# Second attention: rotated heads transposed before the last query projections, gate products before the first weights, router row and constant at its end

## What was changed

The rotated heads' transposes on PE, and ScalarE's copies of them, move ahead of the two `qa2` projections and their copies. The second attention takes its first 12 gate products before the transposes of its first unit, as the first attention does already; the other 116 are spread over units 0 to 13. The router row moves from before unit 0 to unit 14, the router constant to unit 15. The row waits for the last gate copy in both attentions. The gate products no longer wait for the constant.

```diff
--- before.py
+++ after.py
@@ -497,8 +497,6 @@
 
         def gate_share(n, i, units):
 
-            if n == 2:
-                return 128 * (i + 1) // units - 128 * i // units
             left, last = 128 - GATES_FIRST, units - 2
             return left * min(i + 1, last) // last - left * min(i, last) // last
 
@@ -968,8 +966,7 @@
 
                 wr, nr, sh = routers[n]
                 pe.wait_ge(madeV, nth(madeV, ("shift", n)))
-                if n == 1:
-                    pe.wait_ge(emptied, nth(emptied, ("gate", 7)))
+                pe.wait_ge(emptied, nth(emptied, ("gate", 8 * n - 1)))
                 for k in range(KD):
                     last = mm(ps[0:1, 7, 0:nr], sh[:, k:k + 1], wr[:, k, :], start=k == 0, stop=k == KD - 1)
                 last.then_inc(filled, mark(filled, ("router row", n)))
@@ -1011,9 +1008,7 @@
                     group, m, k = i // (2 * KD), i // KD % 2, i % KD
                     if i % (2 * KD) == 0:
                         gate_at[1] = weights(pe, gate_keys[group])
-                        if group == 8:
-                            pe.wait_ge(madeV, nth(madeV, ("constant", 2)))
-                        elif group > 0:
+                        if group % 8 > 0:
                             pe.wait_ge(emptied, nth(emptied, ("gate", group - 1)))
                     last = mm(ps[:, 7, m * T:(m + 1) * T], gate_at[1][:, k, m * P:(m + 1) * P], hT[:, k, 0:T], start=k == 0, stop=k == KD - 1)
                     if i % (2 * KD) == 2 * KD - 1:
@@ -1025,17 +1020,14 @@
 
                 scores(n, 0, units[0])
                 scores(n, 1, units[1])
-                if n == 1:
-                    gate_products(GATES_FIRST)
-                else:
-                    router_row(n)
+                gate_products(GATES_FIRST)
                 turned(n, 0, units[0])
                 for i, u in enumerate(units):
                     if i + 2 < len(units):
                         scores(n, i + 2, units[i + 2])
-                    if n == 1 and i == len(units) - 2:
+                    if i == len(units) - 2:
                         router_row(n)
-                    if i == (len(units) - 1 if n == 1 else 0):
+                    if i == len(units) - 1:
                         router_constant(n)
                     gate_products(gate_share(n, i, len(units)))
                     if i + 1 < len(units):
@@ -1475,12 +1467,6 @@
                     fill2([(lambda b, x=x: ps[:, b, x * 256:(x + 1) * 256],
                             lambda k, x=x, h=h: hT[:, k, (2 * h + x) * P:(2 * h + x + 1) * P], lambda k: w[:, k, :]) for x in range(2)])
                 freeing()
-            for c in range(2):
-                w = weights(pe, ("qa2", c))
-                fill2([(lambda b, m=m: ps[:, b, m * T:(m + 1) * T], lambda k, m=m: w[:, k, m * P:(m + 1) * P],
-                        lambda k: hT[:, k, 0:T]) for m in range(2)])
-                freeing()
-
             pe.wait_ge(madeV, nth(madeV, "rope"))
             for tt in range(TT):
                 for m in range(4):
@@ -1492,6 +1478,13 @@
             for kb in range(4):
                 last = transpose(ps[:, 7, kb * P:(kb + 1) * P], kt1[:, kb, :])
             last.then_inc(filled, mark(filled, "kbT"))
+
+            for c in range(2):
+                w = weights(pe, ("qa2", c))
+                fill2([(lambda b, m=m: ps[:, b, m * T:(m + 1) * T], lambda k, m=m: w[:, k, m * P:(m + 1) * P],
+                        lambda k: hT[:, k, 0:T]) for m in range(2)])
+                freeing()
+
             pe.wait_ge(emptied, nth(emptied, "kbT"))
             pe.wait_ge(emptied, nth(emptied, ("p2", turn2[0] - 1)))
             attention(2, units2)
@@ -1909,8 +1901,6 @@
             for c in range(2):
                 for h in range(2):
                     take2(lambda b: copy(vN[:, 2 * h:2 * h + 2, c * 256:(c + 1) * 256], two(b)))
-            for c in range(2):
-                take2(lambda b: copy(qaT[:, 2 * c:2 * c + 2, :], two(b), 0.125))
             act_.wait_ge(filled, nth(filled, "qbT"))
             for n in range(2):
                 last = copy(qbT[:, 2 * n:2 * n + 2, :], two(ps[:, 4 + n, :]), 0.125)
@@ -1919,6 +1909,8 @@
             copy(kbT[64:128, 1, :], ps[64:128, 6, :])
             copy(kbT[64:128, 0, :], ps[64:128, 7, :])
             copy(kbT[0:64, 1, :], ps[0:64, 7, :]).then_inc(emptied, mark(emptied, "kbT"))
+            for c in range(2):
+                take2(lambda b: copy(qaT[:, 2 * c:2 * c + 2, :], two(b), 0.125))
             attention(2, units2)
             sigmoids("gates2")
             for c in range(4):
@@ -2141,17 +2133,13 @@
             def attention(n, units):
                 maxima(n, 0, units[0])
                 maxima(n, 1, units[1])
-                if n == 2:
-                    router_row(n)
                 normalise(n, 0, units[0])
-                if n == 2:
-                    router_constant(n)
                 for i, u in enumerate(units):
                     if i + 1 < len(units):
                         normalise(n, i + 1, units[i + 1])
-                    if n == 1 and i == len(units) - 2:
+                    if i == len(units) - 2:
                         router_row(n)
-                    if n == 1 and i == len(units) - 1:
+                    if i == len(units) - 1:
                         router_constant(n)
                     if n == 2 and i == 6:
                         bias(1)
```

## The computation

```python
k_a, v_a, k_b, v_b, q_a, q_b, g_a, g_b = split_cols(h @ w_in, IN_SPLITS)
...
o_a = neighbourhood_attention(to_heads(q_a, NA_HEADS) * scale, to_heads(k_a, NA_HEADS),
                              to_heads(v_a, NA_HEADS), k_ca, v_ca, rpb)
qb = axial_rope(rmsnorm(to_heads(q_b, GQA_HEADS), g_qn), row, col) * scale
kb = axial_rope(rmsnorm(to_heads(k_b, GQA_KV_HEADS), g_kn), row, col)
k_all = jnp.concatenate([kb, k_cb], axis=1)
v_all = jnp.concatenate([to_heads(v_b, GQA_KV_HEADS), v_cb], axis=1)
o_b = blocked_gqa(qb.reshape(B, S, GQA_KV_HEADS, G, HEAD_DIM), k_all, v_all)
y = (jax.nn.sigmoid(g_a) * (o_a @ w_out_a) + jax.nn.sigmoid(g_b) * (o_b @ w_out_b)) @ w_o
x = x + gt1 * rmsnorm(y, g_post_mix)
h2 = rmsnorm(x, g_pre_ffn) * (1 + sc2) + sh2
x = x + gt2 * rmsnorm(moe_ffn(h2, w_router, b_router, w_gu, b_gu, w_dn, b_dn), g_post_ffn)
```

## Where the time went without the edit

| | |
|---|---|
| median of 3 runs | 1959.06 us (1958.43 to 1960.88) |
| the profiled execution | 1958.97 us, its span 1957.4 us |
| mean granted TensorE clock | 0.976 |
| TensorE (PE) busy | 1777.1 us, 91% |
| VectorE (DVE) busy | 564.1 us, 29% |
| ScalarE (ACT) busy | 394.2 us, 20% |
| DMA | 626.69 MB, mean 320 GB/s |
| chain that ended last | PE 58%, DMA 34%, DVE 3%, issue 3%, ACT 2% |

### One profiled run, no edit

How to read it: one execution, slowest core, us unless ns; L and a number is a source line. 1 busy time by engine, 2 the same in 40 slices (tenths; PEclk the granted TensorE clock), 3 DMA queues, 4 the chain that set the end, 5 groups by cost and what they waited for, 6 DMA issues and landing times.

```text
span 1957.4 us, 26971 instructions
## 1 busy us (share of the span) xinstructions
PE 1777.1 (91%) x10656; PEld 981.4 (50%) x10657; DVE 564.1 (29%) x1279; ACT 394.2 (20%) x908; POOL 49.4 (3%) x111
## 2 busy tenths in 40 slices
PE   7999999986687899999989999899898999989987
PEld 4766778764454668678733333333333333333332
DVE  4685331221121346442421111111111111111112
ACT  3244551120111411442301111011110111100111
POOL 0040000000000002000000000000000000000000
PEclk9999999998898999999999999999998999999999
DMA  9977113349999648214556999999999799999996
GB/s 397 419 268 298 66 65 125 119 194 413 425 425 422 266 154 346 87 44 137 232 234 256 428 428 428 428 428 428 427 428 428 291 428 428 428 428 428 428 427 282
DMA packets 59256, 626.69 MB, mean 320 GB/s; under 512 B 7136, under 2 KB 11232, under 8 KB 16832
## 3 DMA queue, kind: packets, MB, share of 16 engines
q1 hardware_dynamic: 53440, 603.24, 74.6%
q0 software_dynamic: 5456, 21.11, 2.9%
q10 hardware_dynamic: 272, 1.05, 0.1%
HBM read 624.32 MB, written 1.05 MB: 319 GB/s over the span
## 4 chain that ended last, share of the span: by engine, by line
PE 58%; DMA 34%; DVE 3%; issue 3%; ACT 2%; DVEq 1%; SPq 0%; ACTq 0%
PE ps L512 55%; DMA ring<-in_w_gu_dram 27%; DMA ring<-in_moe_w_gate_dram 4%; PE ps L680 2%; DMA ring<-in_w_dn_dram 1%; DMA ring<-in_moe_w_down_dram 1%; ACT arena L1550 1%; DMA hN<-in_x_dram 1%; ACT arena L1718 0%; DVE stat L2117 0%; DVEq L1992 0%; DVE arena L2134 0%; SPq L537 0%; DVE hN L2007 0%; DVE rstd L1963 0%
## 5 line engine op out<-in xcount | busy, mean ns | idle before, releaser
L512 PE MATMUL ps<-ring,arena 128*64 128x512 f32 (+2 forms) x4288 | 721.7, 553 | 95.4 <-DMA ring<-in_w_gu_dram 48.5
L512 PEld LDWEIGHTS ps<-ring,arena 128*64 128x64 f32 (+1 forms) x4288 | 236.6, 129 | 528.3 <-issue 409.4
L512 PE MATMUL ps<-arena 128*32 128x256 f32 (+13 forms) x2434 | 385.7, 456 | 45.4 <-issue 19.2
L512 PEld LDWEIGHTS ps<-arena 128*64 128x64 f32 (+8 forms) x2434 | 172.8, 147 | 231.5 <-issue 161.0
L512 PE MATMUL ps<-hT,ring 128*128 128x256 f32 (+1 forms) x960 | 234.5, 399 | 4.0 <-ACT hT L1550 1.6
L512 PEld LDWEIGHTS ps<-hT,ring 128*128 128x128 f32 x960 | 178.5, 190 | 58.7 <-issue 35.6
L2383 DVE TENSOR_SCALAR arena<-ps 128x512 f32<-128x512 f32 (+1 forms) x34 | 23.0, 676 | 514.7 <-PE ps L512 514.7
L1550 ACT ACTIVATE arena<-ps 128x512 f32<-128x512 f32 (+4 forms) x189 | 103.5, 571 | 284.3 <-PE ps L512 152.4
L1813 ACT ACTIVATE arena<-ps,mod,gain 128x128 f32<-128x128 f32 x176 | 66.1, 458 | 420.5 <-PE ps L512 420.5
L1825 ACT ACTIVATE arena<-arena 128x512 f32<-128x512 f32 (+1 forms) x44 | 25.3, 575 | 571.6 <-DVE arena L2383 383.1
L512 PEld LDWEIGHTS ps<-arena,hN 128*128 128x128 f32 x896 | 105.0, 194 | 31.5 <-issue 17.0
(11 more groups left out here) (313 smaller groups left out, 939.8 us busy)
## 6 DMA issues: line engine op xcount, KB each, us to landing
ring<-in_w_gu_dram SPq DMA_DIRECT2D x96, 2048.0 KB, 25.5
ring<-in_w_dn_dram SPq DMA_DIRECT2D x64, 2048.0 KB, 21.4
arena<-in_w_gu_dram SPq DMA_DIRECT2D x32, 2048.0 KB, 27.3
ring<-dense_dram SPq DMA_DIRECT2D x56, 1024.0 KB, 7.4
ring<-in_moe_w_up_dram SPq DMA_DIRECT2D x16, 2048.0 KB, 17.5
ring<-in_moe_w_down_dram SPq DMA_DIRECT2D x16, 2048.0 KB, 16.0
ring<-in_ada_w_dram SPq DMA_DIRECT2D x24, 1024.0 KB, 18.9
ring<-in_moe_w_gate_dram SPq DMA_DIRECT2D x8, 2048.0 KB, 21.4
```

Source lines behind the costliest of these rows:

```text
L512: ins = nc.tensor.matmul(*a, start=start, stop=stop, **k)
```

## Measured

New time over old: 1.0087, so slower.

| | median | runs | ratio to the kernel before, 95% interval |
|---|---|---|---|
| before | 1959.48 us | 1958.43 to 1960.88 (4) | |
| changed | 1976.64 us | 1975.42 to 1979.3 (4) | 1.0087 [1.0071, 1.0103] |

The change makes the kernel 17 us slower, where 7.4 us of gain were forecast. The profiled execution took 1975.42 us, its span 1973.8 us.

What follows compares the result with a forecast made beforehand. PE bounds steady units, but entry waits (2.46, 2.86, 0.38 us) and 3.0 us of lower clock make 8.7 us; 8.7 - 0.8 - 0.3 = 7.6, taken as 7.4, gives 1951.7 us, range 1949.3 to 1955.3.

Steps and rivals of the forecast that it cites:

- The copies of the transposes run under the last projections, and the scores then wait under 1 us.: Attention entry: ScalarE copies under 14 us of PE projections; scores then wait 0.60 us plus about 0.2, instead of 2.46.
- Twelve products take 5.5 us and close the wait for the first weights; no product waits for the router constant.: Attention entry: 12 gate products cover 5.4 us from scores to normalised weights, closing waits of 2.86 and 0.38 us.
- The clock stays up with under 1 us of idle time.: Attention entry: granted clock no longer falls to 0.59 and 0.60, saving 3.0 us, lost if it still falls.
- "The router work and the gate products only move.": Second attention: router work (1.5 us) and gate products change place only; no cost was put on this.
- The last two units, left without gate products, cost up to 0.3 us.: Units 14 and 15: weights ready in time, values after 1.5 us of other PE work; cost up to 0.3 us.
- What the attention gives or takes goes through to the end.: Experts after the attention: weight stream waits for slots PE frees, so starts equally earlier; 7.4 us kept to the end.
- its strongest way to a slower kernel: Last units and merge: 4 us of PE waits, lower clock costing another 6 us, 1961 us; slower given 0.02.

## Looking back

### Why the prediction was wrong

**The main cause.** The change takes 12 gate products ahead of the first weights and deals out the others in shares of 8 or 9 to the units of the attention. A gate group is 16 products summed in a PSUM bank, and all eight groups use the same bank. So from there on seven groups end inside a unit's share instead of at its edge, and the next group's first product stands right behind on PE and must wait for ScalarE to empty the bank. It waited 16.4 us in seven places. With 16 products first and nothing else altered the kernel took 1949.99 us, where the kernel before took 1961.55 us on the same chip: 10.6 us less by the ratio, instead of 17 us more. With nothing but the borders shifted by 4 products in the kernel before, it took 1981.71 us, 20.4 us more. Both directions point to the place of the borders: without the moved transposes and router work the loss is there, with them and without the borders inside shares it is gone.

**Why each wait was so long.** The copy of the bank stood in ScalarE's program behind the exponentials of the unit two on, which need VectorE's maximum of scores made only moments earlier. With the copy put ahead of them each wait fell to 0.78 us, and the changed kernel to 1960.21 us. In the kernel before a group ended with a unit's share; the same copy then ran while PE turned and multiplied for some 3 us, and its place in the queue cost nothing.

**The sum.** From the first scores to the merge the attention grew from 113.8 to 133.1 us: 13.3 us more waiting (17.1 against 3.9, the removed waits ahead of the first weights and for the router constant already taken off) and 6.0 us more busy time for the same 722 matmul records. Of these 6.0 us some 5 are the clock, which was lower behind four of the seven waits (8.0 us, against 3.0 us at the entry of the kernel before); about 1 us goes with the waits themselves, as records that no longer follow each other at once overlap less (1.8 us in the kernel with the copy put ahead, at a clock of 1.00). The wait ahead of the scores gave back 1.7 us. That is 19.3 - 1.7 = 17.6 us, against 17.2 measured.

**It stood in the trace of the kernel before.** The first attention already took 12 gate products first. Its smaller shares put two borders inside a share, behind the 16th and the 32nd product, and the other five at an edge. PE waited for ScalarE's copy of the bank at just these two (start, duration, engine, what, and in brackets the wait before it):

```profile
189.07 0.67 PE L512 MATMUL ps<-hT,ring 128*128 128x256 f32 x2 [0.99 <-ACT hN L1550]
...
204.94 0.67 PE L512 MATMUL ps<-hT,ring 128*128 128x256 f32 x2 [1.60 <-ACT hT L1550]
```

Only 2.6 us were lost there, because most borders happened to fall on an edge; in the second attention the same number first puts seven borders inside a share.

Point by point:

- *The copies of the transposes run under the last projections, and the scores then wait under 1 us.* Right: 0.78 us instead of 2.46.
- *Twelve products take 5.5 us and close the wait for the first weights; no product waits for the router constant.* Right. But moving the transposes alone, with the products left where they were, was worth at most little (1959.0 us against 1961.55, not told apart). In its profiled execution the scores started 1.7 us sooner, and the clock behind the next wait (4.04 us) stayed low for longer and took the 1.7 us back: 16 records in 5.36 us instead of 3.69. With products ahead of the first weights that wait is gone.
- *The clock stays up with under 1 us of idle time.* Right at the entry, where the granted clock was 1.00 up to 790 us. It fell later, behind waits that the prediction did not have: to 0.54 at 793 us and to 0.51 at 893 us.
- *"The router work and the gate products only move."* This step failed for the gate products. The forecast put their move at nothing but a change of place, without looking at where their groups of 16 end. It cost seven waits of 16.4 us in all for the copy of the bank, and the lower clock behind four of them. That a group's copy costs nothing held only while the group ended with a share.
- *The last two units, left without gate products, cost up to 0.3 us.* No wait showed there but the 0.70 us for the last copy, which the kernel before has too.
- *What the attention gives or takes goes through to the end.* Right, with the other sign: 1060.8 us before and 1061.0 us after from the merge to the end.

The forecast sought its strongest way to a slower kernel in the last two units, not in the middle, and took it to 1961 us. That waits would lower the clock was the right mechanism in the wrong place. The Trainium skill, "TensorE: Matmul & The Clock Gate", section "HAM oscillation — how this bites in real kernels", tells of a kernel whose repeated waits each set the clock back to 1.2 GHz. The trace agrees in part: the clock was near that level behind the waits that ended at 793.2 and 893.0 us and at 1.00 behind those that ended at 825.2 and 859.4 us. A page's rule would have been of use before predicting too: the Trainium skill, "Perfetto Trace Analysis", section "Matmuls", wants independent groups to rotate through banks so that the copy of one overlaps the next. Here all gate groups share one bank, and the runs show what stood in for rotation, the 3 us of other work between two groups: with it no wait, without it 0.78 us at best and 3.10 at worst.

What stays open: the kernel with 16 products first gained 10.6 us (7.3 to 14.1), while its attention and entry account for 8.4 us, which lies inside that interval; whether the rest is chance was not tried. With the borders shifted in the kernel before, the attention grew by 17.9 us (113.8 to 131.7) of the 20.4 measured (16.3 to 24.5); the same holds.

### What to carry to other kernels

When work is dealt out in shares between other stages, look at where its accumulation groups end relative to the shares, not only at how much lies in each: a group that ends inside a share puts the bank's copy on the path. Move a multiple of the group's length, or, which no run here tried, give the groups a second bank. And where an engine must release something that another waits for, see what stands ahead of the release in its program: an instruction that is waiting itself holds up all that is ready behind it.

### What was not expected of the hardware

The clock fell behind some short waits of PE and not behind others, without order by their length. In the changed kernel it was 0.54 behind a wait of 2.23 us and 0.63 behind one of 2.67, but 1.00 behind one of 3.10 us. In the kernel before with only its borders shifted, two waits of 2.23 and 2.24 us were followed by 8 records in 1.97 us and in 3.60 us. So what the lower clock cost can be read from such a trace afterwards (8.0 us in the changed kernel, from the granted clock of its windows), but which wait would bring it could not be told.
